# Preparation stage of a hybrid encoder layer: head transposes staggered by a step over three banks, splits behind the DeltaNet sums

## What was changed

The preparation's order on three engines is changed; the work is the same. On TensorE and ScalarE a step is now: turn of queries, keys and values of tile t+1, the three head groups (queries twice, keys) of tile t-1, the DeltaNet turn of tile t+1, the two DeltaNet groups of tile t. The five groups going back use three banks, 5, 6 and 7. On VectorE the finish is cut in two: the rotary products and sums of tile t, the DeltaNet sums of tile t+1, then the splits of tile t. The loop on TensorE and ScalarE begins after three steps written out. GpSimd and the transfers stay.

```diff
--- before.py
+++ after.py
@@ -777,6 +777,7 @@
         one = c.sb("one_b", [P, 1])
         ps = c.ps("prep_ps", [P, 8, 512])
         K_TOK, V_TOK, K_T, Q_T = range(4)
+        BACK = (6, 7, 5, 6, 7)
 
         tile_in, stored = ([c.sem(f"{n}{u}") for u in range(B)] for n in ("tile_in", "p_stored"))
         names = ("const_in", "fold_in", "rope_in", "const_done", "qkv_turned", "dn_turned", "qkv_copied", "qk_squared", "dn_copied",
@@ -808,6 +809,30 @@
         def none(u, t, n):
             pass
 
+        def staggered(eng, turn_qkv, finish_heads, turn_dn, finish_dn):
+
+
+            def step(u, t, n):
+                after = (u + 1) % B, t + 1, n + (u + 1) // B
+                more = not isinstance(t, int) or t + 1 < NT
+                if more:
+                    turn_qkv(*after)
+                if not isinstance(t, int) or t:
+                    finish_heads((u - 1) % B, t - 1)
+                if more:
+                    turn_dn(*after)
+                finish_dn(u, t)
+            turn_qkv(0, 0, 0)
+            turn_dn(0, 0, 0)
+            for t in range(B):
+                step(t, t, 0)
+            with eng.Fori(1, NT // B - 1) as i:
+                for u in range(B):
+                    step(u, i * B + u, i)
+            for t in range(NT - B, NT):
+                step(t % B, t, t // B)
+            finish_heads((NT - 1) % B, NT - 1)
+
         def v_part(t, half):
 
             return v_all[:, :, bass.ds(t, 1), half * HD:(half + 1) * HD].rearrange("p n a d -> p n (a d)")
@@ -856,7 +881,7 @@
                 pe.wait_ge(s["const_in"], 80)
                 pe.wait_ge(s["fold_in"], 32)
 
-                def turn(u, t, n):
+                def turn_qkv(u, t, n):
                     pe.wait_ge(tile_in[u], n * 48 + 48)
 
                     pe.wait_ge(s["qkv_copied"], t + 1)
@@ -864,29 +889,36 @@
                     for k in range(6):
                         pe.transpose(ps[:, k // 4, (k % 4) * P:(k % 4 + 1) * P], feat[:, u, k], ident[:])
                     pe.matmul(ps[:, 1, 256:256 + NBA], feat_ba[:, u], fold[:], start=True, stop=True).then_inc(s["qkv_turned"], 1)
+
+                def turn_dn(u, t, n):
                     pe.wait_ge(s["dn_copied"], t + 1)
                     pe.wait_ge(s["dn_scaled"], t + 1)
                     for k in range(12):
                         tr = pe.transpose(ps[:, 2 + k // 4, (k % 4) * P:(k % 4 + 1) * P], feat[:, u, 6 + k], ident[:])
                     tr.then_inc(s["dn_turned"], 1)
 
-                def finish(u, t, n):
-
-                    sources = [dn_q[:, u].rearrange("p (h d) -> p h d", h=NH),
-                               pack[:, u, K_TOK].rearrange("p (h d) -> p h d", h=NH),
-                               f32(q_split[:, u, 0:4]).rearrange("p h s d -> p h (s d)"),
-                               f32(q_split[:, u, 4:8]).rearrange("p h s d -> p h (s d)"),
-                               f32(k_split[:, u]).rearrange("p h s r d -> p (h s) (r d)")]
+                def back(g, t, src):
+
+                    if g == 2:
+                        if not isinstance(t, int) or t:
+                            pe.wait_ge(s["back_copied"], t * 5)
+                    else:
+                        pe.wait_ge(s["back_copied"], t * 5 + (g + 1 if g < 2 else g))
+                    for k in range(4):
+                        tr = pe.transpose(ps[:, BACK[g], k * P:(k + 1) * P], src[:, k], ident[:])
+                    tr.then_inc(s["back_turned"], 1)
+
+                def finish_dn(u, t):
                     pe.wait_ge(s["dn_scaled"], t + 2)
-                    for g, src in enumerate(sources):
-                        if g == 2:
-                            pe.wait_ge(s["split_done"], t + 1)
-
-                        pe.wait_ge(s["back_copied"], t * 5 + max(g + 1, 2))
-                        for k in range(4):
-                            tr = pe.transpose(ps[:, 6 + g % 2, k * P:(k + 1) * P], src[:, k], ident[:])
-                        tr.then_inc(s["back_turned"], 1)
-                pipeline(pe, turn, none, finish)
+                    back(0, t, dn_q[:, u].rearrange("p (h d) -> p h d", h=NH))
+                    back(1, t, pack[:, u, K_TOK].rearrange("p (h d) -> p h d", h=NH))
+
+                def finish_heads(u, t):
+                    pe.wait_ge(s["split_done"], t + 1)
+                    back(2, t, f32(q_split[:, u, 0:4]).rearrange("p h s d -> p h (s d)"))
+                    back(3, t, f32(q_split[:, u, 4:8]).rearrange("p h s d -> p h (s d)"))
+                    back(4, t, f32(k_split[:, u]).rearrange("p h s r d -> p (h s) (r d)"))
+                staggered(pe, turn_qkv, finish_heads, turn_dn, finish_dn)
 
             @block.scalar
             def _(act):
@@ -907,19 +939,27 @@
                     act.wait_ge(s["qkv_copied"], t + 2)
                     act.wait_ge(s["qk_summed"], t + 1)
                     act.activation(qk_sq[:], qk[:, u], ACT.Square).then_inc(s["qk_squared"], 1)
+
+                def turn_dn(u, t, n):
                     act.wait_ge(s["dn_turned"], t + (B + 1))
                     act.wait_ge(s["dn_summed"], t + 1)
                     act.activation(dn_sq[:], ps[:, 2:4].rearrange("p b (n d) -> p (b n) d", d=DH), ACT.Square).then_inc(s["dn_squared"], 1)
                     act.activation(pack[:, u, V_TOK], ps[:, 4], ACT.Copy).then_inc(s["dn_copied"], 1)
 
-                def finish(u, t, n):
+                def back(g, t, dst):
+                    act.wait_ge(s["back_turned"], t * 5 + (g + 1))
+                    act.activation(dst, ps[:, BACK[g]].rearrange("p (n d) -> p n d", n=4), ACT.Copy).then_inc(s["back_copied"], 1)
+
+                def finish_dn(u, t):
+                    back(0, t, pack[:, u, Q_T].rearrange("p (h d) -> p h d", h=NH))
+                    back(1, t, pack[:, u, K_T].rearrange("p (h d) -> p h d", h=NH))
+
+                def finish_heads(u, t):
                     tok = bass.ds(t * P, P)
-                    targets = [pack[:, u, Q_T].rearrange("p (h d) -> p h d", h=NH),
-                               pack[:, u, K_T].rearrange("p (h d) -> p h d", h=NH), qt[:, 0:4, tok], qt[:, 4:8, tok], kt[:, :, tok]]
-                    for g, dst in enumerate(targets):
-                        act.wait_ge(s["back_turned"], t * 5 + (g + 1))
-                        act.activation(dst, ps[:, 6 + g % 2].rearrange("p (n d) -> p n d", n=4), ACT.Copy).then_inc(s["back_copied"], 1)
-                pipeline(act, turn, none, finish)
+                    back(2, t, qt[:, 0:4, tok])
+                    back(3, t, qt[:, 4:8, tok])
+                    back(4, t, kt[:, :, tok])
+                staggered(act, turn_qkv, finish_heads, turn_dn, finish_dn)
 
                 BETA, G, X, E, L, R = range(6)
                 act.activation(gates[:, BETA], ba[:, :, 0:2 * NH], ACT.Sigmoid).then_inc(s["gate_step"], 1)
@@ -968,13 +1008,15 @@
                     dve.tensor_tensor(pack[:, u, K_TOK].rearrange("p (h d) -> p h d", h=NH), ps[:, 3].rearrange("p (h d) -> p h d", h=NH),
                                       along(dn_rs[:, u, 1, NH:2 * NH], 2, DH), ALU.mult).then_inc(s["dn_scaled"], 1)
 
-                def finish(u, t, n):
+                def rotate(u, t, n):
                     dve.wait_ge(s["qk_gained"], t + 1)
                     dve.tensor_tensor(rot_a[:, u], qk_g[:, u], along(rope[:, bass.ds(t, 1), 0].rearrange("p a d -> p (a d)"), 1, NQK),
                                       ALU.mult).then_inc(s["rot_step"], 1)
                     dve.wait_ge(s["rot_b_done"], t + 1)
                     dve.wait_ge(s["rot_step"], t * 3 + 1)
                     dve.tensor_tensor(rot_a[:, u], rot_a[:, u], rot_b[:], ALU.add).then_inc(s["rot_step"], 1)
+
+                def split(u, t, n):
                     dve.wait_ge(s["rot_step"], t * 3 + 2)
                     k_rot = along(rot_a[:, u, NQH:NQK], 2, 2)
                     dve.tensor_copy(q_split[:, u, :, 0], rot_a[:, u, 0:NQH])
@@ -982,7 +1024,23 @@
                     dve.wait_ge(s["rot_step"], t * 3 + 3)
                     dve.tensor_tensor(q_split[:, u, :, 1], rot_a[:, u, 0:NQH], f32(q_split[:, u, :, 0]), ALU.subtract)
                     dve.tensor_tensor(k_split[:, u, :, 1], k_rot, f32(k_split[:, u, :, 0]), ALU.subtract).then_inc(s["split_done"], 1)
-                pipeline(dve, turn, scale, finish, sum_dn)
+                def step(u, t, n):
+                    after = (u + 1) % B, t + 1, n + (u + 1) // B
+                    more = not isinstance(t, int) or t + 1 < NT
+                    scale(u, t, n)
+                    if more:
+                        turn(*after)
+                    rotate(u, t, n)
+                    if more:
+                        sum_dn(*after)
+                    split(u, t, n)
+                turn(0, 0, 0)
+                sum_dn(0, 0, 0)
+                with dve.Fori(0, NT // B - 1) as i:
+                    for u in range(B):
+                        step(u, i * B + u, i)
```

(2 more changed lines are left out.)

## What the kernel has to compute

```python
def token_mixer(h, ...):
    proj = h @ w_in
    aq, ak, av, dqkv, dz, dbeta, da, gates = jnp.split(proj, SPLIT_IDX, axis=-1)
    aq = apply_axial_rope(rms_norm(aq.reshape(B, T, N_Q_HEADS, HEAD_DIM), q_norm_g), tables)
    ak = apply_axial_rope(rms_norm(ak.reshape(B, T, N_KV_HEADS, HEAD_DIM), k_norm_g), tables)
    attn_out = blocked_gqa_attention(aq, ak, av)
    ...                                   # centred convolution and SiLU of dqkv
    dq = l2_normalise(dq.reshape(B, T, N_DN_HEADS, DN_HEAD_DIM))
    dk = l2_normalise(dk.reshape(B, T, N_DN_HEADS, DN_HEAD_DIM))
    ...                                   # decay and beta, then the two scans
```

## Baseline

| what | value |
|---|---|
| time, median of 3 runs | 2807.98 us (2806.55 to 2817.06) |
| profiled execution | 2809.34 us, span 2807.5 us |
| preparation, steady part (679 to 768 us): TensorE busy | 60.63 of 89.00 us |
| the same, VectorE | 68.16 us |
| the same, ScalarE | 52.24 us |
| the same, GpSimd | 66.06 us |
| the same, TensorE clock granted, DMA share | 0.80 of full, 0.76 |

### Profiler output for the unedited kernel

One profiled execution on the slowest core, in us unless ns is written; L12 is line 12 of the kernel. 1 busy time (PEld: TensorE's weight loads), 2 busy tenths in 40 slices (PEclk: granted clock), 3 DMA queues, 4 the chain that ended last, 5 costly groups with the idle time before them and its releaser, 6 DMA issues. The chain is left out here.

```text
span 2807.5 us, 39696 instructions
## 1 busy us (share of the span) xinstructions
PE 2511.9 (89%) x13948; PEld 2279.7 (81%) x13948; DVE 1904.6 (68%) x3630; ACT 1313.0 (47%) x2480; POOL 320.3 (11%) x346
## 2 busy tenths in 40 slices
PE   5999999995669996999795969879999999999998
PEld 4899989995557775888784758679999998888887
DVE  6689879984768886766553434377888775566464
ACT  4465434442558884465343303255555554333342
POOL 0120000004720002111101323200000000000000
PEclk7999999997879997898798989999999999999999
DMA  3353523436710003232324575545547556546474
GB/s 116 124 178 118 176 96 111 137 117 169 207 48 12 12 12 118 78 108 79 108 84 171 194 220 177 205 156 173 173 143 236 162 158 202 165 158 217 153 243 144
DMA packets 337120, 396.85 MB, mean 141 GB/s; under 512 B 28800, under 2 KB 274432, under 8 KB 331968
## 3 DMA queue, kind: packets, MB, share of 16 engines
q1 hardware_dynamic: 303408, 371.72, 41.3%
q10 hardware_dynamic: 33552, 23.04, 2.5%
HBM read 269.38 MB, written 124.55 MB: 140 GB/s over the span
## 5 line engine op out<-in xcount | busy, mean ns | idle before, releaser
L389 PE MATMUL proj_ps<-x_hi,win_hi 128*128 128x384 f32 x1064 | 363.9, 342 | 35.4 <-DVE win_lo L573 22.0
L389 PE MATMUL proj_ps<-x_lo,win_hi 128*128 128x384 f32 x1064 | 361.1, 339 | 0.0
L389 PE MATMUL proj_ps<-x_hi,win_lo 128*128 128x384 f32 x1064 | 361.0, 339 | 0.0
L2481 PE MATMUL ff_ps<-ffx_hi,w_hi 128*128 128x384 f32 x896 | 303.4, 339 | 22.8 <-DVE ffx_lo L2557 9.3
L2481 PE MATMUL ff_ps<-ffx_hi,w_lo 128*128 128x384 f32 x896 | 302.1, 337 | 0.0
L2481 PE MATMUL ff_ps<-ffx_lo,w_hi 128*128 128x384 f32 x896 | 301.8, 337 | 0.0
L2877 PE MATMUL ff_ps<-w_hi,hid_lo 128*128 128x512 f32 x672 | 261.4, 389 | 0.0
L2877 PE MATMUL ff_ps<-w_lo,hid_hi 128*128 128x512 f32 x672 | 261.4, 389 | 0.0
L2877 PE MATMUL ff_ps<-w_hi,hid_hi 128*128 128x512 f32 x672 | 261.4, 389 | 0.0
L389 PEld LDWEIGHTS proj_ps<-x_hi,win_hi 128*128 128x128 f32 x1064 | 204.0, 192 | 40.0 <-DVE x_lo L577 22.8
L2958 DVE TENSOR_TENSOR hid_lo<-hid_raw,hid_hi 128x1024 fp32r<-128x1024 f32 x84 | 102.8, 1224 | 180.0 <-ACT hid_hi L2887 180.0
(11 more groups left out here) (305 smaller groups left out, 5565.4 us busy)
## 6 DMA issues: line engine op xcount, KB each, us to landing
s_hq_s<-ff_stage SPq DMA_DIRECT2D x32, 1344.0 KB, 6.2
hid_raw<-s_hq_s SPq DMA_DIRECT2D x84, 512.0 KB, 4.3
win_raw<-in_w_in SPq DMA_DIRECT2D x38, 1024.0 KB, 5.4
w_raw<-in_w_ff_in SPq DMA_DIRECT2D x32, 1024.0 KB, 5.5
pack_in<-s_dn_s SPq DMA_DIRECT2D x24, 1024.0 KB, 7.0
w_raw<-in_w_ff_out SPq DMA_DIRECT2D x16, 1024.0 KB, 7.1
w_part<-in_w_ff_out SPq DMA_DIRECT2D x16, 1024.0 KB, 7.0
s_gate_s<-proj_stage SPq DMA_DIRECT2D x32, 384.0 KB, 6.0
```

What stands on the lines that cost most here:

```text
L389: mm = pe.matmul(out, w[:, q, k], x[:, q, k], start=k == 0 and first == 0, stop=k == KH - 1 and first == 2)
L2481: mm = pe.matmul(out, w[:, q, k], x[:, q, k], start=fresh and k == 0 and first == 0, stop=k == KH - 1 and first == 2, skip_group_check=not ...
```

## Measured

Change in run time: -0.8%.

The changed kernel took 2784.23 us (median of 7 runs, 2780.47 to 2795.01) against 2807.98 us (7 runs, 2785.16 to 2817.06): a ratio of 0.992, 95% interval 0.9893 to 0.9947, or 15 to 30 us less. The forecast was 2,798 us with 2,790 to 2,804.

What follows compares the result with a forecast made beforehand. One loop through TensorE, ScalarE, VectorE and GpSimd was taken to bound the preparation's step: 9.3 us against 10.1, times eleven 9 us, plus 1 us for the stagger, off 2,808 us gives 2,798 us, range 2,790 to 2,804.

Steps and rivals of the forecast that it cites:

- one loop: Preparation step: TensorE transposes, ScalarE squares, VectorE sums, GpSimd power, VectorE scaling, back to TensorE; about 10.1 us.
- the splits' 1.31 us: VectorE, preparation: squares lie ready 1.31 us before the sum starts; splits moved behind the sum take this off the loop.
- priced at 1 us in all: TensorE, preparation: no waits on splits in the path, part of the twelve transposes' 2.79 us at higher clock; 1 us.
- From the sums to the scaling: VectorE, from start of sum to DeltaNet scaling: 1.5 us for sums and 2.5 for splits and query/key scaling, 4.0 us.
- From the scaling to the sums: Rest of the step: two scalings 1.3 us, transposes until the squares 3.0 us, squares 1.0 us.
- VectorE, not GpSimd's power, ends the wait: Before the DeltaNet scaling: VectorE's splits and query/key scaling take 2.5 us, GpSimd's power 1.64 to about 2.1.
- The forecast way to be slower: TensorE: late, low-clock head transposes, held by copies, delay DeltaNet transposes; step about 0.5 us longer, 2,814 us; slower 0.04.

Runs made afterwards that it cites:

- the stagger alone: Changed kernel with VectorE's program of before (splits ahead of the DeltaNet sums), keeping TensorE's and ScalarE's new order over three banks: ratio 0.9998 to the kernel before.
- the second series: The changed kernel measured again with no edit, against the kernel before: ratio 0.9935 (0.9913 to 0.9957), stage 118.9 us.

## Afterwards

### Why the prediction fell short, and what closed the step

**Main cause.** In the kernel before, two chains of nearly the same length closed the step of 10.3 us by turns. One went through GpSimd: gains, sine products, rotary sum, splits, DeltaNet sums, power. The other went through TensorE and ScalarE: splits, head transposes, the next query transposes, their copies, the query sums, the rotary sum, splits. The change cuts both. With the splits behind the sums, GpSimd's power runs beside the splits and the query scaling and drops out of the first chain; the stagger takes the head transposes out of the second. VectorE is busy 95.08 us in the stage before and after; what fell is its idle time. The wait for the power, 13.5 us in ten steps, is gone, and the other waits, 8.6 us in ten steps for sine products and copies, are now 8.0 us in nine, all for the sine products. Only together do the two parts pay: with VectorE's order alone VectorE waited 36.1 us in nine steps for the copies, the stage grew from 132.4 to 151.0 us and the kernel was 19 us slower; with the stagger alone the stage stayed at 133.0 us and the time at a ratio of 0.9998; with both the step is 8.9 us, the stage 117.75 and 118.9 us in two traces, and the kernel 0.992 and 0.9935 of the time before.

**One loop was seen where there were two.** The prediction drew one loop (transposes, squares, sums, power, scaling) and took the splits' 1.31 us ahead of the sum off it. The squares did lie ready that long, but this loop closed no step: in ten steps before, VectorE never waited for the squares. And the stagger was priced at 1 us in all, for a clock. It was the condition of the rest: between VectorE's order alone and the full change lie some 33 us of stage (151.0 against 117.75). The trace before held the hint: in ten steps VectorE waited for the sine products in six and for ScalarE's copies in four. A wait that changes its releaser from step to step meant two chains near the same length here, and cutting one showed nothing or worse. A test fell into the same hole: with one of the two sine products left out of the kernel before, the stage was expected at 124 to 127 us and took 131.2, because the wait for the copies (5.5 us in six steps) took the place of that for the products.

**The step was mis-sized at both ends.** Before, it was taken as about 10.1 us; by the DeltaNet scalings, (788.10 - 674.78) / 11, it was 10.30. After, it was forecast at 9.3 us and came to 8.89. From the sums to the scaling the forecast counted 4.0 us; the trace after shows 3.73 (731.44 to 735.17), since where splits, query scaling and DeltaNet scaling meet, each starts 0.08 to 0.09 us before the record of the one before ends. From the scaling to the sums it counted 5.3, and 5.26 was measured; that this agrees is luck, for the rotary sum ended it, not the squares. So eleven steps gained 15.5 us and not 9 (the stage as a whole 14.65, with its fill and drain).

**The forecast kept everything outside the stage as it was, and there it missed its range.** With the stage's 14.65 us alone the kernel before, at 2807.98 us, would come to about 2,793 us, inside 2,790 to 2,804. The measured 2784.23 us is some 9 us below that; these lie outside the stage, and their cause is open (below).

**The clock of the DeltaNet transposes rose, and was not the gain.** The twelve DeltaNet transposes took 2.62 to 2.79 us in the steady steps before and 1.50 to 2.74 after, and the stage's granted clock went from 0.77 to 0.83 of 2.4 GHz. With the stagger alone they took 2.04 to 2.52 us at an unchanged step. With the head groups moved behind them four of ten took 2.79 us, the others 1.50, and the stage took 118.7 us, against 118.9 for the change itself. For these twelve the clock matters only as the next bound: with a sine product left out of the changed kernel, steps with slow transposes took 9.06 us and the others 8.04. The head and query transposes are another matter, for they stand in the second chain: in the kernel before with a sine product left out, the copies held VectorE in just the six steps in which these ran slower (10.41 to 11.26 us a step, the other four 9.53 to 9.79).

**What was right.** VectorE, not GpSimd's power, ends the wait for the DeltaNet scaling: 13.5 us of waiting in ten steps before, none after. The forecast way to be slower was seen too: in one step after the change the head transposes ran at the lower clock and held the DeltaNet transposes until 728.27 us, 0.8 us behind the scaling; the rotary sum still ended later, so it cost nothing.

**What stays open.** The stage explains 13.5 to 14.65 us. The medians differed by 23.7 and 22.6 us; the interval of the second series (12 to 24 us) holds the stage's gain, that of the first (15 to 30 us) just misses it. Single executions differ by as much in the DeltaNet stage, whose program is unchanged: 357.3 us before, 353.0 and 341.8 us in the two traces of the changed kernel, 358.1 us in the changed kernel with the head groups moved behind the DeltaNet transposes, and 340.6 us in the kernel before with a sine product left out. That is a cause of spread, shown under both orders. The time goes with the granted clock of the whole execution: in 32 runs of the kernel before, from 2816.9 us at 0.932 to 2787.82 us at 0.949. The changed kernel's two series have a median of 0.947 and 0.946, the 32 runs 0.940. The stage itself is part of that; whether the change also brings the later stages a higher clock is not settled. The forecast range of 14 us had no room for it: the kernel before alone ran from 2787.82 to 2818.87 us in 32 runs.

### What to carry to other kernels

Where engines run in program order and wait on each other, look at who releases one instruction step by step, not at the total: two releasers that alternate can be two loops of one length, as here, and then a change has to cut both to show. Before an instruction is put later on one engine, follow what another engine has standing behind the wait for it: here the late splits would have held the next tile's query transposes, and the stagger was what let them pass. Work whose result is ready before it is wanted (the DeltaNet transposes here) gives nothing when it quickens, until the next bound reaches it.

### What the runs showed of the hardware

**The granted clock in an unchanged stage goes with the total.** A stretch of 100 us of the DeltaNet stage, about 188 us from its start, before (columns: stretch and length; then busy us and instructions of TensorE, its weight loads, VectorE, ScalarE, GpSimd; granted TensorE clock, DMA share, GB/s):

```profile
1300.00:1400.00 100.00, 83.08 (x578) 78.53 (x578) 60.55 (x295) 36.52 (x108) 14.51 (x16) 0.75 0.23 82
```

and in the second trace of the changed kernel:

```profile
1285.80:1385.80 100.00, 83.84 (x695) 78.99 (x694) 70.77 (x374) 40.20 (x118) 17.01 (x18) 0.91 0.28 95
```

At a mean of 0.91 of 2.4 GHz in place of 0.75, 695 matmuls fit where 578 did, at the same busy share; the whole stage took 341.8 us in place of 357.3. The kernel before with one sine product left out has 0.91 and 696 matmuls there too, so the change is not needed for it.

**GpSimd's sine products take 1.70 or 2.35 us, by what VectorE does.** Two steps before:

```profile
728.33 2.35 POOL L1015 TENSOR_TENSOR rot_b<-qk_gained,rope 128x320 f32<-128x320 f32 x2 [0.19 <-POOL qk_gained L1009]
...
729.14 0.81 DVE L973 TENSOR_TENSOR rot_a<-qk_gained,rope 128x640 f32<-128x640 f32 x1
...
738.18 1.70 POOL L1015 TENSOR_TENSOR rot_b<-qk_gained,rope 128x320 f32<-128x320 f32 x2 [0.19 <-POOL qk_gained L1009]
```

In the first VectorE's rotary product, which reads two SBUF tensors, falls within them; in the second it starts only as they end (739.82), and with VectorE's order alone, where VectorE stood idle, they took 1.69 us. The Trainium skill, "GPSIMD Engine Reference", Specifications, says that GpSimd shares its SBUF interfaces with VectorE and that VectorE instructions with two SBUF inputs contend. The trace agrees, with 0.65 us a step, and in a step of the changed kernel the product falls within them as well (728.89 us, the sine products 2.35 us). In the trace before, the four steady steps at 1.70 us are those in which the copies held VectorE and so put its product behind the sine products; the shorter sine products make up for part of that delay.
